# Two-layer expert-choice block on one core: router logits in column groups, one top-k search for both token sets, expert sums transposed by feature chunk, square-root table loaded before the last square

### Which function is being tuned?

```python
def modulate(x, g, shift, scale):
    y = xf * lax.rsqrt(jnp.mean(xf * xf, axis=-1, keepdims=True) + EPS) * g
    return y * (1.0 + scale) + shift

def expert_choice_ffn(h, w_router, w_gate, w_up, w_down):
    B, n, D = h.shape
    cap = EC_CAPACITY_FACTOR * n // N_EXPERTS          # 2 * n / 16: 64 tokens of x, 32 of ctx
    logits = jnp.einsum('bnd,de->bne', h, w_router).astype(jnp.float32)
    aff = jax.nn.softmax(logits, axis=-1)
    g, idx = lax.top_k(aff.transpose(0, 2, 1), cap)
    xs = jax.vmap(lambda hb, ib: hb[ib])(h, idx)
    a = jnp.einsum('becd,edf->becf', xs, w_gate)
    u = jnp.einsum('becd,edf->becf', xs, w_up)
    y = jnp.einsum('becf,efd->becd', jax.nn.silu(a) * u, w_down)
    y = y * g[..., None].astype(y.dtype)
    return jax.vmap(lambda yb, ib: jnp.zeros((n, D), yb.dtype).at[ib.reshape(-1)].add(yb.reshape(-1, D)))(y, idx)

    for i in range(DEPTH_2):                           # second_block, 2 layers
        hx = modulate(x, norm1_g[i], sh1, sc1)
        hc = modulate(ctx, norm1_g[i], csh1, csc1)
        ...
        x_new = x + g1 * ox
        x_new = x_new + g2 * expert_choice_ffn(modulate(x_new, norm2_g[i], sh2, sc2),
                                               w_router[i], w_gate[i], w_up[i], w_down[i])
        if not last:
            ...
            ctx = ctx + cg2 * expert_choice_ffn(modulate(ctx, norm2_g[i], csh2, csc2),
                                                w_router[i], w_gate[i], w_up[i], w_down[i])
        x = x_new
```

### What does the change do?

- The router's logits are computed in column groups: for each chunk, tokens are cut into blocks of 128, and each block's 32-column product (16 router columns and 16 that are not used) goes to its own 32 partitions of the bank, so one copy of up to 128 x 128 and one transpose for each set take the place of a copy of 16 x 512 (or 16 x 256) and one transpose for each block.
- Affinities of x and context lie in one tile of 48 rows (x in rows 0 to 15, context in 32 to 47, -1 elsewhere), and one search of 8 rounds finds both; the context's results are copied out after round 4, those of x after round 8. In the last layer the search has x alone, 16 rows as before.
- The first layer's sums of x are transposed chunk by chunk, where it was token block by token block; those of the context are transposed in the last layer, behind the x norm's spread, and added behind its scaling, in 4 banks in place of 8.
- Before the last of 8 squares ScalarE runs a square root of one column into a tile that nothing reads (`idle`), in all norms that use `squares` with 8 chunks.

The core of the diff:

```diff
@@ -600,11 +603,12 @@
+        LGF = (W[:, 16384:16384 + 7 * NE], W[:, 18688:18688 + 7 * NE])
-            FIND.append((W[0:NE, at:at + CAPX + CAPC], W[0:NE, at + 128:at + 128 + CAPX + CAPC].bitcast(mybir.dt.uint32),
-                         W[0:NE, at + 256:at + 256 + 4 * P].rearrange("p (a c) -> p a c", a=4),
+            FIND.append((W[0:48, at:at + CAPX], W[0:48, at + 128:at + 128 + CAPX].bitcast(mybir.dt.uint32),
+                         W[0:64, at + 256:at + 256 + 2 * P].rearrange("p (a c) -> p a c", a=2),
...
@@ -850,9 +854,13 @@
                     if b is not None:
                         shift(cnt, b, dst, "h_ready")
 
+            idles = iter([idle[:, k:k + 1] for k in range(16)])
+
             def squares(cnt, src, sq, stands):
 
                 for c in range(cnt):
+                    if c == cnt - 1 and cnt == DC:
+                        act.activation(next(idles), eps[:, :], ACT.Sqrt)
                     act.wait_ge(*stands(c))
                     act.activation(sq(c), src(c), ACT.Square).then_inc(S["sq_ready"], 1)
 
...
@@ -981,14 +989,14 @@
 
             for i in range(LAYERS):
                 sets = SETS[i]
-                HTOK, LG, L1, AT = LAY[i]
+                HTOK, LG, L1, (LT, AT) = LAY[i]
                 hx = lambda c: HT[:, c, 0:T]
                 hc = lambda c: HT[:, c, T:A]
                 xc = lambda c: XC[:, c, T:A]
                 if i:
                     norm((T, DC, x1, hx, (i, "n1x"), lambda c: mod2[:, i, 0, 0, c:c + 1], hx,
                           lambda c: me.read((i - 1, "lastS", "x"), c)))
-                    squares(DC, xc, hc, lambda c: me.read((i - 1, "lastS", "c"), c))
+                    squares(DC, xc, hc, lambda c: me.read((i - 1, "lastS", "c"), c // 2))
 
                 units = iter(qk_units(i))
                 for t in (2, 3, 4):
...
@@ -1049,7 +1057,8 @@
                     a0, n = SET[s]["at"], SET[s]["tok"]
                     act.wait_ge(*me.full((i, "lgT"), j))
                     b = me.bank((i, "lgT"), j)
-                    act.activation(AT[:, a0:a0 + n], b[0:NE, 0:n], ACT.Copy).then_inc(me.freed((i, "lgT"), j), 1)
+                    g = 32 * SET[s]["tc"]
+                    act.activation(LT[0:g, j, :], b[0:g, 0:P], ACT.Copy).then_inc(me.freed((i, "lgT"), j), 1)
                 act.wait_ge(*me.next("lg_ready"))
                 na = AC if i == 0 else TC
                 lg = LG[:, 0:na, :].rearrange("p a b -> p (a b)")
...
@@ -1563,12 +1573,20 @@
 
             for i in range(LAYERS):
                 sets = SETS[i]
-                HTOK, LG, L1, AT = LAY[i]
+                HTOK, LG, L1, (LT, AT) = LAY[i]
                 hx = lambda c: HT[:, c, 0:T]
                 hc = lambda c: HT[:, c, T:A]
                 xc = lambda c: XC[:, c, T:A]
                 if i:
                     norm(((i, "n1x"), T, DC, x1, lambda c: ac2[:, i, 0, 0, c:c + 1], hx, "scaled"))
+                if i:
+                    for c in range(DC):
+                        dve.wait_ge(*me.full((0, "lastS", "c"), c // 2))
+                        b = me.bank((0, "lastS", "c"), c // 2)
+                        ins = v.scalar_tensor_tensor(xc(c), b[:, c % 2 * C:c % 2 * C + C], mod2[:, 0, 1, 5, c:c + 1], xc(c),
+                                                     ALU.mult, ALU.add)
+                        if c % 2:
+                            ins.then_inc(me.freed((0, "lastS", "c"), c // 2), 1)
                 units = iter(qk_units(i))
                 for t in (2, 3, 4):
                     for k in range(in_banks(i, t)):
...
@@ -1654,9 +1672,12 @@
                         v.memset(buf, 0.0).then_inc(S["pt_ready"], 1)
 
                 na = AC if i == 0 else TC
+                if i == 0:
+                    v.memset(AT, -1.0).then_inc(me.stepped(), 1)
+                    v.memset(FIND[0][2][32:64, :, :], 0.0).then_inc(me.stepped(), 1)
                 dve.wait_ge(*me.full((i, "lg")))
                 b = me.bank((i, "lg"))
-                v.tensor_copy(LG[:, 0:na, :], b[:, 0:na * NE].rearrange("p (a b) -> p a b", a=na)).then_inc(
+                v.tensor_copy(LG[:, 0:na, :], b[:, 0:na * 32].rearrange("p (a b) -> p a b", a=na)[:, :, 0:NE]).then_inc(
                     me.freed((i, "lg")), 1)
                 dve.wait_ge(*me.read((i, "lg")))
                 v.reduce_max(L1[:, 0, 0:na], LG[:, 0:na, :], AX).then_inc(me.stepped(), 1)
...
@@ -1671,38 +1692,41 @@
                 TOPV, TOPI, TOPR, IDX, GATE, TOK = FIND[i]
                 v.tensor_tensor(LG[:, 0:na, :], LG[:, 0:na, :], bc(2), ALU.mult).then_inc(S["aff_ready"], 1)
                 for j, s in enumerate(sets):
-                    o = SET[s]
-                    a0, n, cap = o["at"], o["tok"], o["n"]
-                    aff = AT[:, a0:a0 + n]
-                    if j == 0:
-                        for j2, s2 in enumerate(sets):
-                            a2, n2 = SET[s2]["at"], SET[s2]["tok"]
-                            dve.wait_ge(*me.full((i, "aT"), j2))
-                            b = me.bank((i, "aT"), j2)
-                            v.tensor_copy(AT[:, a2:a2 + n2], b[0:NE, 0:n2]).then_inc(me.freed((i, "aT"), j2), 1)
+                    dve.wait_ge(*me.full((i, "aT"), j))
+                    b, r, n = me.bank((i, "aT"), j), slice(32 * j, 32 * j + NE), SET[s]["tok"]
+                    v.tensor_copy(AT[r, 0:n], b[r, 0:n]).then_inc(me.freed((i, "aT"), j), 1)
+                for j, s in enumerate(sets):
                     dve.wait_ge(*me.read((i, "aT"), j))
-                    for r in range(cap // 8):
-                        c0 = j * CAPX + 8 * r
-                        top = TOPV[:, c0:c0 + 8]
-                        v.max(top, aff).then_inc(me.stepped(), 1)
+                both = slice(0, 48 if i == 0 else NE)
+
+                def repeat(j, s):
+
+                    o, r = SET[s], slice(32 * j, 32 * j + NE)
+                    for k, src in ((0, TOPI), (1, TOPV)):
+                        last = v.tensor_copy(TOPR[r, k, :].rearrange("p (q c) -> p q c", c=o["n"]),
+                                             src[r, 0:o["n"]].unsqueeze(1).to_broadcast([NE, o["parts"], o["n"]]))
+                    last.then_inc(S["a_ready"], 1)
+
+                for r in range(CAPX // 8):
+                    top, aff = TOPV[both, 8 * r:8 * r + 8], AT[both, :]
+                    v.max(top, aff).then_inc(me.stepped(), 1)
+                    dve.wait_ge(*me.steps())
+                    v.max_index(TOPI[both, 8 * r:8 * r + 8], top, aff).then_inc(me.stepped(), 1)
+                    dve.wait_ge(*me.steps())
+                    if i == 0 and r == CAPC // 8 - 1:
+                        repeat(1, "c")
+                    if r < CAPX // 8 - 1:
+                        v.match_replace(aff, top, aff, -1.0).then_inc(me.stepped(), 1)
                         dve.wait_ge(*me.steps())
-                        v.max_index(TOPI[:, c0:c0 + 8], top, aff).then_inc(me.stepped(), 1)
-                        dve.wait_ge(*me.steps())
-                        if r < cap // 8 - 1:
-                            v.match_replace(aff, top, aff, -1.0).then_inc(me.stepped(), 1)
-                            dve.wait_ge(*me.steps())
-                    for k, src in ((0, TOPI), (2, TOPV)):
-                        last = v.tensor_copy(TOPR[:, k + j, :].rearrange("p (q c) -> p q c", c=cap),
-                                             src[:, j * CAPX:j * CAPX + cap].unsqueeze(1)
-                                             .to_broadcast([NE, o["parts"], cap]))
-                    last.then_inc(S["a_ready"], 1)
+                repeat(0, "x")
+                for j, s in enumerate(sets):
                     dve.wait_ge(*me.full((i, "idx"), s))
                     b = me.bank((i, "idx"), s)
-                    v.tensor_scalar(IDX[:, j, :], b[:, 0:NE], float(o["parts"]), iota[:, CAPX + j:CAPX + j + 1],
+                    v.tensor_scalar(IDX[:, j, :], b[:, 0:NE], float(SET[s]["parts"]), iota[:, CAPX + j:CAPX + j + 1],
                                     ALU.mult, ALU.add).then_inc(me.stepped(), 1)
                     if i:
                         v.tensor_copy(TOK[:, j, :], b[:, 0:NE]).then_inc(me.stepped(), 1)
-                    v.tensor_copy(GATE[:, j, :], b[:, NE:2 * NE]).then_inc(me.freed((i, "idx"), s), 1)
+                    v.tensor_copy(GATE[:, j, :], b[:, 32:32 + NE]).then_inc(me.freed((i, "idx"), s), 1)
                     dve.wait_ge(*me.read((i, "idx"), s))
                     dve.wait_ge(*me.steps())
                     dve.sem_inc(S[f"idx_ready_{s}"], 1)
...
@@ -2098,11 +2121,22 @@
 
             for i in range(LAYERS):
                 sets = SETS[i]
-                HTOK, LG, L1, AT = LAY[i]
+                HTOK, LG, L1, (LT, AT) = LAY[i]
                 hx = lambda c: HT[:, c, 0:T]
                 hc = lambda c: HT[:, c, T:A]
                 if i:
                     norm((i, "n1x"), T, DC, hx, (i, "n1xb"))
+                    pe.wait_ge(S["sums_loaded_c"], 16)
```

(91 more changed lines are left out.)

### Where does the old version spend its time?

The page is one execution under the profiler, slowest core; times in us unless marked ns, Lnnn a source line. Parts: engine busy times, 40 slices in busy tenths (PEclk is TensorE's granted clock), DMA queues, the critical chain, the costliest instruction groups (busy, mean ns, idle before and its releaser), DMA issues.

```text
span 2746.3 us, 31076 instructions
## 1 busy us (share of the span) xinstructions
PE 2566.9 (93%) x12762; PEld 1318.9 (48%) x12762; DVE 962.3 (35%) x1862; ACT 457.3 (17%) x965; POOL 127.5 (5%) x131
## 2 busy tenths in 40 slices
PE   7999999999999999998969999999799968998888
PEld 3544444458886446755534444444456533332222
DVE  5544554656677731273230000000225341111112
ACT  2131212020010020142221111111212321111110
POOL 1000000000000000000011111111000000000000
PEclk9999999999999999999989999999899988999999
DMA  8732333433444741010249999999511058999998
GB/s 312 259 98 95 100 123 122 143 111 108 126 136 172 306 168 39 31 62 16 98 171 400 404 403 402 399 401 401 183 62 62 19 205 346 420 421 421 421 421 359
DMA packets 158886, 614.27 MB, mean 224 GB/s; under 512 B 12944, under 2 KB 81168, under 8 KB 100368
## 3 DMA queue, kind: packets, MB, share of 16 engines
q1 hardware_dynamic: 144624, 574.52, 54.2%
q0 software_dynamic: 12720, 34.71, 4.1%
q10 hardware_dynamic: 1456, 3.86, 0.4%
HBM read 599.39 MB, written 19.42 MB: 225 GB/s over the span
## 4 chain that ended last, share of the span: by engine, by line
PE 31%; issue 15%; SPq 10%; DMA 7%; DVE 4%; ACT 1%; POOL 0%; ACTq 0%; POOLq 0%; DVEq 0%
PE ps L1758 30%; SPq L622 10%; DMA expert_sums_x<-W 6%; DVE stat L1296 1%; DMA W<-in_w_down 1%; ACT W L882 1%; DVE W L1689 1%; DVE W L1687 0%; DVE W L1692 0%; PE ps L2357 0%; DMA W<-h_rows_x,W 0%; DVE XC L1459 0%; DVE stat L1300 0%; PE ps L1882 0%; POOL W L790 0%
## 5 line engine op out<-in xcount | busy, mean ns | idle before, releaser
L1758 PE MATMUL ps<-W 128*32 128x256 f32 (+8 forms) x3416 | 688.8, 480 | 31.3 <-ACT W L895 7.5
L1758 PE MATMUL ps<-HT,ring 128*128 128x512 f32 (+1 forms) x1776 | 641.6, 521 | 17.6 <-DMA ring<-in_w_in 6.7
L1758 PEld LDWEIGHTS ps<-W 128*32 128x32 f32 (+4 forms) x3416 | 330.2, 145 | 354.7 <-issue 267.4
L1758 PEld LDWEIGHTS ps<-HT,ring 128*128 128x128 f32 x1776 | 339.9, 192 | 308.8 <-issue 284.7
L1758 PE MATMUL ps<-ring,W 128*32 128x256 f32 (+2 forms) x2976 | 428.6, 487 | 16.5 <-ACT W L1071 4.5
L1758 PE MATMUL ps<-W,ring 128*128 128x512 f32 (+3 forms) x912 | 360.3, 553 | 5.1 <-DVE W L1365 4.1
L1758 PEld LDWEIGHTS ps<-ring,W 128*32 128x32 f32 (+2 forms) x2976 | 160.7, 125 | 273.3 <-issue 217.4
L1139 DVE CUSTOM_DVE_ANT_0 prods<-ring,cond,pcol 128x1024 f32<-128x1024 f32 x208 | 266.9, 1283 | 45.0 <-DMA ring<-in_ada_w 21.8
L1758 PEld LDWEIGHTS ps<-W,ring 128*128 128x128 f32 (+2 forms) x912 | 169.3, 186 | 190.9 <-issue 186.4
L1758 PE MATMUL ps<-HT,W 128*64 128x512 f32 (+2 forms) x1232 | 196.5, 474 | 8.9 <-ACT W L1071 3.5
L1717 DVE TENSOR_TENSOR W<-ps,W 128x512 f32<-128x512 f32 (+1 forms) x32 | 17.9, 558 | 509.8 <-PE ps L1758 509.8
(11 more groups left out here) (210 smaller groups left out, 1358.3 us busy)
## 6 DMA issues: line engine op xcount, KB each, us to landing
ring<-in_w_gate SPq DMA_DIRECT2D x99, 1024.0 KB, 8.1
ring<-in_w_up SPq DMA_DIRECT2D x67, 1024.0 KB, 12.9
W<-in_w_up SPq DMA_DIRECT2D x60, 1024.0 KB, 17.9
W<-in_w_down SPq DMA_DIRECT2D x60, 1024.0 KB, 15.0
ring<-in_ada_w SPq DMA_DIRECT2D x48, 1024.0 KB, 5.0
HT<-in_w_down SPq DMA_DIRECT2D x44, 1024.0 KB, 17.5
ring<-in_w_down SPq DMA_DIRECT2D x35, 1024.0 KB, 26.0
ring<-in_w_in SPq DMA_DIRECT2D x30, 1024.0 KB, 7.6
```

The source lines that it names most:

```text
L1758: ins = nc.tensor.matmul(o, l, r, start=start, stop=stop)
```

### How long did it take before?

| | |
|---|---|
| time, median of 3 runs | 2744.58 us (2743.81 to 2747.57) |
| the profiled execution's own time | 2748.09 us |
| its span | 2746.3 us |
| mean granted TensorE clock | 0.98 of full speed |
| PE busy / DVE / ACT / POOL | 93% / 35% / 17% / 5% |
| HBM read / written | 599.39 MB / 19.42 MB, 225 GB/s over the span |

### What was expected?

One chain of expert sums, norm, router and first gather was taken to bound the change. Terms 6 + 3.7 + 2.5 + 2.2 + 2 + 4.5 = 20.9 us, taken as 20 for losses at landings: 2724.5 us, range 2715 to 2734.

### Did it help?

Run time stayed within half a per cent, down by 0.48%.

The changed kernel takes 2733.58 us, median of 5 runs (2730.67 to 2735.71), beside 2745.80 us, median of 5, for the kernel before: ratio 0.9952, 95% interval 0.9941 to 0.9962, so faster by 10 to 16 us. The forecast was 2724.5 us, range 2715 to 2734; the median lies 0.4 us inside the slow end of that range, and its executions reach beyond it.

A forecast was written before the change was run, and what follows sets the result against it.

The forecast's parts named there:

- What is saved ahead of a loop moves the rest forward whole: Both expert loops: weights wait in full buffers and streams start with the first expert, so router savings move everything behind forward.
- One search is worth 4.5 us, and costs by columns, not by rows: First layer's search: the context's gather follows that of x after about 1.3 us, 4.9 us saved less 0.4 us for copies.
- the forecast's rival, a cost by rows and 36 us more: Search: three times the rows make rounds of 2.27 us into 6.8 us, giving 2761 us; chance of slower 0.04.
- The turn between the layers is worth 6 us: Between the layers: the norm's root comes 8 us earlier, the moved context transposes give 2 us back, leaving -6 us.
- the first add was to come 3.5 us earlier: Turn between the layers: by chunk the first add waits for 4 x transposes instead of 25, say 3.5 us earlier.
- the table load was to leave the chain: Turn between the layers: the root comes without the table load, part of the 8 us by which it moves forward.
- the context's transposes, moved behind the norm, give back 2 us: Turn between the layers: 16 transposes stand behind the norm, where PE waits about 1.7 us anyway, and return 2 us.
- Logits: 3.7 us in the last layer: Last layer's router: with four column groups the logits end some 0.4 us behind ScalarE's last chunk, -3.7 us.
- Logits: 2.5 us in the first layer: First layer's router: column groups save about 2.5 us, as the context's chunks come last there.
- The table load is worth 1.1 us in each router: Both routers: a load of 1.28 us between last square and root moves to an idle stretch, -1.1 us each.
- 2 us at the norms of the first block: First block's two norms: moving the table load off the chain gives perhaps 2 us together.

### Why the time fell by 12 us and not by 20

The main cause of the gain, its largest single part, is the one search for x and context: the first expert of the first layer starts 4.0 us earlier for it. With two searches put back into the changed kernel, the context's gather was issued 6.21 us behind that of x where one search has 1.34 us, and the way from the first search round to the first expert rose from 25.81 to 29.83 us. The turn between the layers gives 3.0 us (26.04 to 23.06 us), of which 0.55 us is an earlier landing of the first load, the logits 1.8 us in the first layer and 1.5 us in the last, the early table load 1.1 us in the two routers, and the last layer's gather landed 1.0 us faster (9.72 to 8.75 us from its issue to the first product; in six other traces of changed kernels that was 7.5 to 9.9 us, so no finding). Sum, with small pieces: 12.7 us of span behind the first router's last add. The measured ratio was 0.9952, interval 0.9941 to 0.9962, for 2733.58 us.

The main causes of what is missing from the forecast 20.9 us are the turn, 3.0 us short, and the last layer's logits, 2.2 us short, 2.0 us of it because TensorE's granted clock stayed at 0.50 behind them. The first layer's logits lack 0.7 us, the table loads in the routers 1.1 us, the search 0.6 us and the first block's norms all of their 2 us; 1.5 us came unforecast from the gather and the loops. The forecast range of 2715 to 2734 us held with 0.4 us to spare; with most terms too large, that is in part luck.

Point by point, as the forecast had it:

- **What is saved ahead of a loop moves the rest forward whole: right.** The weight queue waits with full buffers ahead of both loops, which then run at 400 and 420 GB/s. From the first expert to the load of the sums it took 538.16 us before and 538.02 us after, and the last loop to the end 471.08 and 470.72 us, although both start earlier.
- **One search is worth 4.5 us, and costs by columns, not by rows: right in kind, 0.6 us too large.** 3.9 us between the traces (4.42 us at the gathers, less 0.50 us for the copies put in), 4.0 us when it was undone. The gathers came 4.8 us closer together, but the first expert follows the context's gather after 4.44 us where it was 4.04 us. A round over 48 rows of 512 took 2.29 us (1378.42 to 1380.71), over 16 rows 2.28 us (2233.12 to 2235.40); the forecast's rival, a cost by rows and 36 us more, did not come.
- **The turn between the layers is worth 6 us: wrong, it is 3.0 us, and 2.4 us without the luck of an earlier landing.** Two terms failed. First, the first add was to come 3.5 us earlier, as it waits for 4 transposes and no longer for 25; it came 1.8 us earlier (8.39 us behind the first load's issue, 10.21 us before). The four blocks land at 1946.4, 1947.6, 1948.8 and 1950.1 us, and every chunk needs all four; in token order most of the 32 transposes fall into these gaps. With token order put back alone the first add came 1.5 us later and the first input product only 1.05 us later, since by chunk the adds then wait for transposes and follow each other every 0.86 us, by token every 0.67 us. The clock has a part in this: from the first landing to about 1955 us it was granted at 0.50, and 4 transposes of a chunk took 0.86 us. At the full clock they would take about 0.5 us, an estimate from 1.91 us for 16, less than an add; that was not tried. Second, the table load was to leave the chain. Before, it ran under the context's transposes and cost nothing; now those are gone from there, and it stands before the last square, which had been ready. With the early load taken out the turn was even 0.27 us shorter, 0.71 us counted from the first landing; with it ahead of the first square the root came 1.15 us earlier. The term that held is that the context's transposes, moved behind the norm, give back 2 us: 1.5 us (from the root to the first input product 4.26 us before, 5.75 us after), because they ran at half clock: 3.55 us, against 1.91 us in a run where the clock had risen, where they gave back nothing.
- **Logits: 3.7 us in the last layer: right for the logits, wrong for what follows.** From the first shift to the copy of the logits it took 9.55 us before and 6.10 us after, 3.45 us less. But the search started only 1.47 us earlier. The old products of 512 columns, one after another for 8.65 us, had brought TensorE's granted clock back from its lower level (1.2 GHz, 0.50 until 2236.2 us) to full speed (2.4 GHz, 1.00 from there on) before they ended; the new ones, short and waiting on ScalarE, left it at 0.50 through the next 16 transposes, which took 3.62 us where they took 1.97 us, and delayed the turn of the affinities, itself 1.35 us where it took 0.61 us. With useless products added to keep TensorE busy the clock was at 1.00 and the time from the logits' copy to the search fell from 6.31 to 4.42 us, beside 4.33 us before; in all six traces with the new logits and without those products it was 5.84 to 6.72 us. The Trainium skill, TensorE: Matmul & The Clock Gate, part 1 (The HAM clock gate), gives 106.7 ns from one product of 128 columns to the next at the lower clock and 55.6 ns at the upper, nearly a factor of two. The trace agrees in the factor: 3.62 and 1.97 us for 16 transposes in float32, 1.84 times.
- **Logits: 2.5 us in the first layer: right for the logits, 0.7 us too much for what follows.** From the first shift to the copy of the context's logits it took 11.38 us before and 9.06 us after, 2.32 us less; the search started 1.77 us earlier. The affinities are now turned by 12 instructions in 1.08 us where 6 took 0.82 us, as the context's go to rows 32 to 47 of the tile, and the copies behind them took 1.13 us where they took 1.01 us. The clock fell there too but was back by the 16 transposes, which took 1.97 us as before.
- **The table load is worth 1.1 us in each router: too much,** 0.34 and 0.77 us. TensorE adds up the last squares while the table loads, so only the part that sticks out beyond the sums is on the chain: in the last router the root followed the last square by 1.32 us before and 0.55 us after. In the first router the sums of both sets, 2.0 us for x alone, start with the last output product and end the wait now. The Trainium skill, ScalarE: Activation LUTs, What ACT_TABLE_LOAD costs, gives about 1283 ns for the load itself and about 2.66 us with a drain for each switch. The trace agrees in the load, 1.283 us for each, but before the change it took from the last square's end (2227.30) to the root (2228.62) 1.32 us in all, so no second part is seen there, and the measured 1.32 us is what counts here.
- **2 us at the norms of the first block: not shown, and the forecast had no row behind it.** Its second norm takes 1.95 us from the last square's start to the root before and 1.18 us after, its first 0.96 us longer than before (from the third square to the root 6.14 against 5.18 us), as the load delays the last square there too. The first router's last add came anywhere between 1355.1 and 1362.7 us in eight traces, which hides both. The norm ahead of the second block has another code and its load stayed where it was.

What stays open: how much of the last router's 2 us could be had without the cost of the useless products. That was not tried.

### What carries over to other kernels?

Two searches by the same rounds of 8 that lie in rows beside each other cost as one here (2.29 us a round over 48 rows, 2.28 us over 16); look for the second of two short chains that both end at one wait. A table load put ahead belongs where the engine idles: at the turn it did better ahead of the first of a row of squares than of the last. Put before the last it was hidden in the routers, where a square came every 6.87 us, and not at the turn, where one came every 0.86 us. And work taken off TensorE may leave it at half clock for what follows at once, so a saving in short products is to be counted together with the next few microseconds of TensorE's work.

### What did the runs show of the hardware?

- Granted clock: in the last router the lower level held for 3.4 us before the change and for 10.2 us in the changed kernel; with filler products (useless ones that keep TensorE busy) it did not come at all. Where the moved transposes met the full clock they took 1.91 us, at 0.52 of it 3.55 us, in kernels that differ only in where a table is loaded on another engine, ScalarE.
- Four loads of 512 KB issued within 1.84 us on one queue landed one after the other, 1.1 to 1.3 us apart, the first 4.2 us after its issue (4.1 to 4.9 us in eight traces).
- Four column groups, 8 instructions of 128 columns with 32-column weights, took 0.43 us together at full clock (from 1367.48 us), and ScalarE's chunks every 0.66 us set the pace; the same chunk as 2 instructions of 512 columns took 0.86 us before.
